# Projection pieces of two hybrid mixers: token block by token block instead of chunk by chunk, with one evacuation per bank

**Trace summary.** One profiled execution on the slowest core, in us unless ns is written; L12 is line 12 of the kernel. 1 busy time (PEld: TensorE's weight loads), 2 busy tenths in 40 slices (PEclk: granted clock), 3 DMA queues, 4 the chain that ended last, 5 costly groups with the idle time before them and its releaser, 6 DMA issues.

```text
span 2559.3 us, 30989 instructions
## 1 busy us (share of the span) xinstructions
PE 2429.9 (95%) x11413; PEld 1991.0 (78%) x11413; DVE 1839.2 (72%) x1994; ACT 1149.7 (45%) x1342; POOL 1038.0 (41%) x521
## 2 busy tenths in 40 slices
PE   7999889999999989999999999999899999997998
PEld 6887667788788766778887888888788788786886
DVE  6875547789789554679979869965688778746544
ACT  4344443443443544445445444454444444444443
POOL 4852220476476221138736738810067276200000
PEclk9999999999999999999999999999999999998999
DMA  7765333666666443267767769854277587553553
GB/s 243 246 200 165 103 99 120 209 225 219 198 227 215 148 140 99 92 230 261 264 212 248 255 199 283 262 169 154 86 258 249 184 268 251 197 181 99 189 192 103
DMA packets 312484, 495.30 MB, mean 194 GB/s; under 512 B 14478, under 2 KB 221610, under 8 KB 312266
## 3 DMA queue, kind: packets, MB, share of 16 engines
q1 hardware_dynamic: 289306, 412.54, 49.5%
q0 software_dynamic: 22800, 80.54, 9.9%
q10 hardware_dynamic: 288, 1.05, 0.1%
HBM read 493.02 MB, written 1.05 MB: 193 GB/s over the span
## 4 chain that ended last, share of the span: by engine, by line
PE 83%; DVE 9%; ACT 4%; issue 1%; ACTq 1%; DMA 1%; SPq 0%; DVEq 0%; PEldq 0%
PE ps L800 80%; DVE wlo L452 4%; PE ps L1058 2%; ACT whi L439 1%; ACTq L371 1%; ACT work L1361 1%; PE ps L936 0%; PE ps L920 0%; ACT arena L1335 0%; DMA raw<-in_w_ffn_gu_dram 0%; DVE ps L1802 0%; PE ps L1029 0%; DVE arena L1745 0%; DVE work L2185 0%; DVE arena L1744 0%
## 5 line engine op out<-in xcount | busy, mean ns | idle before, releaser
L452 DVE TENSOR_TENSOR wlo<-raw,whi 128x2048 fp32r<-128x2048 f32 (+5 forms) x405 | 1084.6, 2680 | 320.1 <-ACT whi L439 314.5
L800 PE MATMUL ps<-whi,HThi 128*128 128x512 f32 (+3 forms) x2328 | 932.4, 401 | 53.0 <-ACT arena L1335 12.0
L439 ACT ACTIVATE whi<-raw 128x2048 fp32r<-128x2048 f32 (+4 forms) x405 | 753.0, 1862 | 386.7 <-PE ps L800 377.4
L800 PE MATMUL ps<-wlo,HThi 128*128 128x512 f32 (+3 forms) x2328 | 911.8, 392 | 0.0
L800 PE MATMUL ps<-whi,HTlo 128*128 128x512 f32 (+3 forms) x2328 | 910.5, 391 | 0.0
L727 POOL TENSOR_TENSOR arena<-arena,cond 128x1024 f32<-128x1024 f32 x184 | 517.6, 2813 | 204.8 <-DVE arena L1745 94.0
L800 PEld LDWEIGHTS ps<-whi,HThi 128*128 128x128 f32 (+1 forms) x2328 | 440.5, 189 | 157.3 <-issue 18.6
L800 PEld LDWEIGHTS ps<-wlo,HThi 128*128 128x128 f32 (+1 forms) x2328 | 440.9, 189 | 93.2
L800 PEld LDWEIGHTS ps<-whi,HTlo 128*128 128x128 f32 (+1 forms) x2328 | 441.8, 190 | 83.7
L800 PE MATMUL ps<-whi,AThi 128*128 128x512 f32 x824 | 324.0, 393 | 5.4 <-DVE HTlo L1725 4.2
L800 PE MATMUL ps<-wlo,AThi 128*128 128x512 f32 x824 | 321.6, 390 | 0.0
(11 more groups left out here) (207 smaller groups left out, 1468.0 us busy)
## 6 DMA issues: line engine op xcount, KB each, us to landing
raw<-in_ffn_w_dram SPq DMA_DIRECT2D x330, 512.0 KB, 4.8
raw<-in_w_ffn_gu_dram SPq DMA_DIRECT2D x176, 512.0 KB, 4.8
arena<-in_mod_w_dram POOLq DMA_DIRECT2D x144, 512.0 KB, 5.2
raw<-in_w_ffn_down_dram SPq DMA_DIRECT2D x88, 512.0 KB, 4.4
raw<-in_w_in_dram SPq DMA_DIRECT2D x40, 1024.0 KB, 5.0
raw<-in_even_w_in_dram SPq DMA_DIRECT2D x12, 1024.0 KB, 5.1
raw<-in_conv_w_in_dram SPq DMA_DIRECT2D x12, 1024.0 KB, 5.2
raw<-in_w_out_dram SPq DMA_DIRECT2D x8, 1024.0 KB, 5.1
```

What stands on the lines that cost most here:

```text
L439: i = nc.scalar.activation(whi[0:rows, r, a:b], raw[0:rows, r, a:b], ACT.Copy)
L452: i = nc.vector.tensor_tensor(wlo[0:rows, r, a:b], raw[0:rows, r, a:b], whi[0:rows, r, a:b].bitcast(F32), ALU.subtract)
L800: return nc.tensor.matmul(o, lhsT, rhs, start=first, stop=last)
```

**Timings so far.**

| | before |
|---|---|
| time, median of 3 runs | 2563.88 us (2563.43 to 2564.13) |
| profiled execution: its span | 2559.3 us |
| TensorE (PE) busy | 2429.9 us, 95% |
| VectorE (DVE) busy | 1839.2 us, 72% |
| ScalarE (ACT) busy | 1149.7 us, 45% |
| GpSimd (POOL) busy | 1038.0 us, 41% |
| mean granted TensorE clock | 0.987 |
| chain that ended last: TensorE's share | 83% |

**Computes.**

```python
def hybrid_mixer(h, w_in, ...):
    (q_a, k_a, v_a, f_a, q_b, k_b, v_b, q_c, c_kv, q_i, k_i, w_i, gates) = jnp.split(h @ w_in, ...)
    y_a = forgetting_attention(q_a, k_a, v_a, f_a + b_forget)      # 6 heads
    y_b = stick_breaking_attention(q_b, k_b, v_b)                  # 5 heads
    ...                                                            # latent and index path
    y_c = dsa_attention(q_c, k_c, v_c, q_i, k_i, w_i)              # 5 heads, top-k
    g_a, g_b, g_c = jnp.split(jax.nn.sigmoid(gates), 3, axis=-1)
    merged = g_a * (y_a @ w_up_fox) + g_b * (y_b @ w_up_sb) + g_c * (y_c @ w_up_dsa)
    return merged @ w_out
```

**Change tried.** A piece of TensorE is now two chunks of one token block, in place of one chunk of both: pieces 0 and 1 of a unit are block 0's four chunks, pieces 2 and 3 are block 1's. After piece 1 of a group's second unit TensorE raises a new semaphore, `group_block`, and ScalarE evacuates block 0's bank at that piece; block 1's bank is evacuated after piece 3, as both were before. Each evacuation raises `group_taken` by one, so that the counts that VectorE waits for are doubled. TensorE waits for one evacuation ahead of piece 0 and for the other ahead of piece 2 of the next group's first unit. The matmuls, their number and their sizes, the weight units and the evacuating instructions are the same.

```diff
             def part(u, j, c, n, ev):          # TensorE
-                r, at = u % RING, c * n
+                b = c // 2
                 if c == 0:
-                    if j == 0:
-                        settle(taken, "group_taken")
                     wait_lo(pe, u)
-                kc = 4 * j + c
-                for b in range(NB):
+                if j == 0 and c % 2 == 0 and taken:
+                    taken.pop()
+                    take("group_taken")
+                for k in (2 * (c % 2), 2 * (c % 2) + 1):
+                    kc, at = 4 * j + k, k * n
                     i = three(ps[:, 6 + b, 0:n], HThi[:, kc, b * P:(b + 1) * P], HTlo[:, kc, b * P:(b + 1) * P],
-                              whi[:, r, at:at + n], wlo[:, r, at:at + n], kc == 0, kc == DC - 1)
+                              whi[:, u % RING, at:at + n], wlo[:, u % RING, at:at + n], kc == 0, kc == DC - 1)
                 if c == 3:
                     i.then_inc(s_used, 1)
-                    if j:
-                        taken.append(1)
+                if j and c == 1:
+                    i.then_inc(sem("group_block"), 1)
+                if j and c % 2:
+                    taken.append(1)
...
             def part(u, j, c, n, ev):          # ScalarE
                 if c == 1:
                     split.upto(u + RING)
-                if (j, c) == (1, 3):
-                    act.wait_ge(s_used, u + 1)
+                if j and c % 2:
+                    b = c // 2
+                    if b:
+                        act.wait_ge(s_used, u + 1)
+                    else:
+                        take("group_block")
                     kind, dst, rstd = ev
-                    for b in range(NB):
-                        if kind == "tanh":
-                            i = A(dst[b], ps[:, 6 + b, 0:n], ACT.Tanh, scale=half_rstd[:, b:b + 1])
-                        else:
-                            i = A(dst[b], ps[:, 6 + b, 0:n], ACT.Copy, scale=rstd[:, b:b + 1])
+                    if kind == "tanh":
+                        i = A(dst[b], ps[:, 6 + b, 0:n], ACT.Tanh, scale=half_rstd[:, b:b + 1])
+                    else:
+                        i = A(dst[b], ps[:, 6 + b, 0:n], ACT.Copy, scale=rstd[:, b:b + 1])
                     i.then_inc(sem("group_taken"), 1)
...
-                    dve.wait_ge(sem("group_taken"), (len(PJ_LATER) + 3 * D // 512) * (ph["l"] + 1))
+                    dve.wait_ge(sem("group_taken"), NB * (len(PJ_LATER) + 3 * D // 512) * (ph["l"] + 1))
...
-                    dve.wait_ge(sem("group_taken"), (len(PJ_LATER) + 3 * D // 512) * ph["l"] + 1)
+                    dve.wait_ge(sem("group_taken"), NB * ((len(PJ_LATER) + 3 * D // 512) * ph["l"] + 1))
```

**Effect.** Change in run time: -1.1%.

| | before | changed |
|---|---|---|
| median of the first comparison | 2563.65 us (4 runs, 2558.46 to 2564.13) | 2534.07 us (4 runs, 2533.22 to 2538.85) |
| ratio, 95% interval | | 0.9891, [0.9879, 0.9903] |
| second comparison (both kernels run again) | 2563.96 us (13 runs) | 2537.88 us (4 runs, 2537.57 to 2545.45) |
| ratio, 95% interval | | 0.9917, [0.9897, 0.9937] |
| profiled execution of the first comparison: its span | 2559.3 us | 2531.8 us (its own time 2533.6 us) |

The kernel became faster, by 29.6 us in the medians of the first comparison and by 26.1 us in those of the second. The mean of all eight runs of the changed kernel is 2537.4 us, that of the 46 runs of the kernel before in the two later sets of experiments 2563.4 us: 26.0 us.

A forecast was written before the change was run, and what follows sets the result against it. TensorE was taken to bound the mixers, standing still at group ends for evacuations. At most 23.5 us off, some 3 to 4 us back, so 20 us: 2563.9 - 20 = 2544 us, range 2537 to 2555 us.

The forecast's parts named there:

- TensorE's clock: Over the whole kernel: the prediction's sum holds no term for a change of the clock.
- That TensorE stood still at a group's end until both banks were empty, and that this was the gain: Mixers, group ends: TensorE waits 24.7 us in all for ScalarE's evacuations; 22.4 us at the groups' starts should vanish.
- That both evacuations fit under the other block's 2.7 us of matmuls: Mixers: one evacuation of 0.64 us hides behind twelve matmuls of the other block, some 2.7 us.
- That is 23.5 us at most: Mixer joins: 22.4 us at groups' starts plus about half of 2.3 us ahead of the transposes, as the most gained.
- Some 3 to 4 us I expect back as waits: TensorE: 3 to 4 us return as waits for VectorE's and ScalarE's attention steps, which lie close behind.
- The way to end slower, ScalarE held up by twenty more stops: ScalarE's stream: each stop delays an exponential 1.98 us, adding 40 us, about 2580 us; slower by over 0.2%: chance 0.05.
- The range: Whole kernel's time: 2537 to 2555 us, meant to hold it 8 times in 10.

**Why the prediction was right in its mechanism and too small in its size.**

The prediction was 2544 us, 20 us off, with a range of 2537 to 2555. Measured were 2534.07 us, 29.6 us off and outside the range; when both kernels ran again, 2537.88 us, 26.1 us off and just inside it. Two things failed in the sum: the cost of a stop was put too low, and TensorE's clock was put at nothing. Each kernel was traced twice, once in each comparison; these are the first and the second pair of traces below.

**That TensorE stood still at a group's end until both banks were empty, and that this was the gain: right, and the main cause.** At 16 joins of the two mixers TensorE waited 24.7 us for ScalarE's evacuations; in the changed kernel 1.4 us are left (2.1 us in a second trace). Counted from start to start of the matmuls, the 16 joins became 26.1 us shorter (25.3 us in the second trace). The measured gain is 26.0 us between the mean of eight runs and that of 46 runs of the kernel before; that the two are this close is partly luck, since longer waits elsewhere and the clock, both told below, nearly cancel. The time follows the joins through the experiments:

| kernel | joins shorter by | median less than before by |
|---|---|---|
| the new order alone, both banks emptied at the end | -0.4 us | -1.1 us |
| the new order, one wait for both banks | 8.0 us | 10.8 us |
| banks handed over singly in the old order | 11.5 us | 12.7 us |
| the change, every bank emptied twice | 24.1 us | 19.3 us |
| the change | 26.1 and 25.3 us | 29.6 and 26.1 us |

**That both evacuations fit under the other block's 2.7 us of matmuls: right.** With every bank evacuated twice, a group's start waited at one place only, 0.3 us. The kernel took 2543.8 us all the same, 6.7 us more in the mean than the changed kernel for 25.0 us more of ScalarE's work: the evacuations are hidden, but ScalarE's time is not free. Both halves of the change are needed: the order alone gained nothing, and the handover alone less than half, because ScalarE reaches the end of the group late, in the softmax stage only behind an exponential that waits for transposes behind that same end. The new order puts block 0's evacuation ahead of that exponential and block 1's matmuls behind block 0's evacuation.

**"That is 23.5 us at most": this step failed; the joins gave 26.1 us.** The sum took the idle times of the waits for the whole cost of a join. Matmuls that do not wait overlap, and a restarted one is followed later; at the first softmax join 1.55 us of idle time were 1.78 us between starts. Over 16 joins the 23.3 us of waits that went were 26.1 us (25.3 us in the second trace). The Trainium skill's page Trainium Kernel Development and Optimization (Performance Expectations) calls TensorE's busy time a bad measure of how close a kernel is to its roofline, because matmuls are pipelined. This case's trace shows the like of the idle time, by the 1.55 and 1.78 us.

**TensorE's clock stood in the sum at nothing, and no reason was given: the other step that failed.** From start to start, the stretches in which one of two compared executions ran at the lower clock are 3.0 us shorter in the changed kernel in the first pair of traces and 1.7 us in the second. That this belongs to the change is not shown; over all runs the mean clock is 0.988 in both kernels.

**"Some 3 to 4 us I expect back as waits": right in kind and about right in size.** The waits of TensorE on all else rose from 92.3 us (117.0 - 24.7) to 95.0 us (96.4 - 1.4) in the first pair, and from 92.6 us (117.4 - 24.8) to 96.7 us (98.8 - 2.1) in the second. The largest rise is that of two waits on VectorE, behind a step of the stick-breaking heads and behind the scaling of a norm: 9.2 and 10.8 us together in the two traces of the kernel before, 13.3 and 13.4 us in those of the changed one. From start to start 1.6 us came back in the first pair and 4.4 us in the second.

With these terms both pairs close: 26.1 + 3.0 - 1.6 = 27.5 us, which is the difference of the spans, and 25.3 + 1.7 - 4.4 = 22.6 us, where the spans differ by 22.7 us. The first comparison came out 9.6 us beyond the forecast 20. Of these, 2.6 us are the joins, 3.0 us the clock, and 1.9 us what did not come back; the other 2.1 us lie between the medians' 29.6 us and the profiled executions' 27.5 us, which is scatter of the runs.

**The way to end slower, ScalarE held up by twenty more stops: it did not happen.** ScalarE's waits for the transposes ahead of its exponentials fell, from 82.1 to 73.6 us over the span, and in neither trace does a row of TensorE's waits name an exponential.

**The range** was too narrow at its fast end. The kernel before alone scatters from 2556.6 to 2570.7 us over those 46 runs. The range should have left room for a stop that costs more than its idle time, and for the clock.

What the mean clock lacks of 1, times the span, would be a wrong price for the clock: by it the second pair would have lost 1.7 us (27.1 us before, 28.8 us in the changed kernel), where the starts say 1.7 us gained. A slow stretch costs little where TensorE waits anyway. In the second pair the changed kernel ran at 0.53 from 17 to 24 us and the kernel before at full clock, and both did 12 matmuls there (stretch, its length, PE busy and matmuls, granted clock, DMA share, GB/s; the kernel before first):

```profile
17.00:24.00 7.00, 5.14 (x12) 1.00 0.51 160
17.00:24.00 7.00, 5.46 (x12) 0.53 0.49 160
```

Whether the mixers themselves keep a higher clock with fewer stops stays open; two traces of each kernel do not settle it.

**What to carry to other kernels.**

Where an accumulating engine shares two banks between groups that follow on each other, order the work so that one bank is finished half a group earlier, and let both sides hand over each bank by itself. Here the order alone gained nothing and the handover alone less than half of the whole. The evacuation is then hidden behind the other bank's work (0.68 us against 2.7 us here), but more work of the evacuating engine can still show up elsewhere: 25 us more of it cost 6.7 us. Look also at where the evacuating engine's own program puts the evacuation: behind an operation that waits for the accumulating engine, no semaphore makes it earlier. A stop of TensorE costs more than the idle time that its wait row shows, here 12% more over 16 stops.

**What was not expected of the hardware.**

The same kernel's time follows the granted TensorE clock from run to run: over 46 runs of the kernel before, with mean clocks from 0.985 to 0.991 and times from 2556.6 to 2570.7 us, a higher clock went with a shorter time (correlation -0.84), some 1.8 us for each 0.001. The timeline of the kernel before shows one place where the clock fell:

```profile
299.98 0.57 PE L800 MATMUL ps<-whi,HTlo 128*128 128x512 f32 x1
300.34 0.63 PE L800 MATMUL ps<-wlo,HThi 128*128 128x512 f32 x1
300.77 0.63 PE L800 MATMUL ps<-whi,HThi 128*128 128x512 f32 x1
```

Starts are 0.43 us apart there, against 0.23 us at the full clock: it is the lower of the two levels (1.2 and 2.4 GHz), right after a stretch in which TensorE waited several times (for evacuations and for copies of ScalarE, 1.2 and 1.5 us among them, up to 297 us). In the windows view (stretch, its length, PE busy and matmuls, granted clock, DMA share, GB/s) these 5 us have a mean of 0.66:

```profile
300.00:305.00 5.00, 5.00 (x17) 0.66 0.02 5
```

In the changed kernel's first trace the same place (290 to 295 us) ran at the full clock, after nearly the same waits (0.7 us in place of 1.2 us ahead of the transposes), and other places fell instead, such as 365 us:

```profile
290.00:295.00 5.00, 4.48 (x23) 1.00 0.05 17
365.00:370.00 5.00, 5.00 (x20) 0.66 0.01 3
```

That first trace is the exception: in the other seven traces of this case, the second one of the changed kernel among them, the clock fell within eight matmuls of the same place. The second trace of the changed kernel:

```profile
290.00:295.00 5.00, 4.48 (x17) 0.66 0.02 5
```

So the same stretch of work usually, but not always, runs slow, and two single traces can differ by 3 us through the clock (the first pair's 3.0 us). The Trainium skill's page TensorE: Matmul & The Clock Gate (What's actually happening) says that the number of slow matmuls at a kernel's start varies between runs of the same kernel. Here it varies in the middle of one too: the two traces of the kernel before were at the lower level for 24 and 17 us between 240 and 1100 us.
